# At five norms, GpSimd makes the high and low part of the second weight piece of the product that follows

## The edit

At the five norms (latent attention, two expert layers, two MLPs), the second piece of the product is taken out of the order of ScalarE and VectorE. GpSimd makes its high part with a copy and its low part with a subtraction, as soon as the slot has arrived and TensorE is done with the piece two before it; for the latent attention it also waits until the output sums of the first expert layer have been read. TensorE waits for GpSimd's signal at that piece. The other pieces stay where they were, and the signals that count them leave the pieces of GpSimd out.

```diff
+        by_pool = []
+        nth_split = lambda p: p + 1 - sum(q < p for q in by_pool)
+        second_to_pool = lambda: by_pool.append(len(pieces) + 1)
...
-            TE.wait_ge(S["w_split"], p + 1)
+            if p in by_pool:
+                TE.wait_ge(S["pool_low"], by_pool.index(p) + 1)
+            else:
+                TE.wait_ge(S["w_split"], nth_split(p))
...
+        def left_to_pool(part):
+            assert split_at[part] in by_pool
+            split_at[part] += 1
+
+        def split_pool(k):
+
+            p = by_pool[k]
+            i = pieces[p][0]
+            GE.wait_ge(S[f"weights_in_{i % RING}"], weights_in(i))
+            GE.wait_ge(S[piece_done[p - 2][0]], piece_done[p - 2][1])
+            w = piece(p, big)
+            GE.tensor_copy(high_part(p, w), w).then_inc(S["pool_high"], 1)
+            GE.wait_ge(S["pool_high"], k + 1)
+            GE.tensor_tensor(piece(p, ring_r), w, high_part(p, w).bitcast(F32), ALU.subtract)\
+                .then_inc(S["pool_low"], 1)
...
-            VE.wait_ge(S["w_high"], p + 1)
+            VE.wait_ge(S["w_high"], nth_split(p))
...
         def mlp_pe(L):
             z = z2
             norm_ended_pe(z.sq)
+            second_to_pool()
             split_linear("mlp1", z.h_high, h_low, DC, D_FF, "act", "relu_out", first="x_split",
                 arriving=PAIRS_AFTER_TWO)
...
                 SE.activation(z.h_high[:, part, :], h[:, part, :], ACT.Copy).then_inc(S["norm_high"], 1)
-            split_high()
+            left_to_pool("high")
             for p in range(2, 2 * NF + 2):
...
             norm_split_dve(z.rs, V["ln_mlp"][:, 8 * L:8 * L + 8], h_low, z.h_high)
-            split_low()
+            left_to_pool("low")
             for p in range(2, 2 * NF + 3):
...
             if stage(2):
                 peer_pool(0)
+            if stage(3):
+                GE.wait_ge(S["sums_read"], 4)
+                split_pool(1)
             if stage(4):
                 peer_pool(1)
+            for L in range(DEPTH):
+                if stage(6 + L):
+                    split_pool(3 + L)
```

More of the change, by code:

```diff
@@ L2313, in peer_dve @@
             shifted_norm_dve(z.rs, mod_cols(L, 4), mod_cols(L, 3), h_low, parts_of(h_high))
-            for _ in range(HP // 2 - 1):
+            left_to_pool("low")
+            for _ in range(HP // 2 - 2):
                 split_low()
@@ L2500, in peer_pool @@
         def peer_pool(L):
+            split_pool(2 * L)
             for j in range(NKEY):
```

## The computation

```python
def rmsnorm(x, w):
    xf = x.astype(jnp.float32)
    y = xf * lax.rsqrt(jnp.mean(xf * xf, axis=-1, keepdims=True) + EPS)
    return (y * w.astype(jnp.float32)).astype(x.dtype)
...
        h = rmsnorm(x, norm_mix[layer]) * (1.0 + sc1) + sh1        # first block, each layer
...                                                                # latent attention (layer 1):
    cq, ckv, k_rope = jnp.split(h @ w_in, [MLA_Q_RANK, MLA_Q_RANK + MLA_KV_RANK], axis=-1)
...
        h = rmsnorm(x, norm_ffn[layer]) * (1.0 + sc2) + sh2        # expert layer:
    q = (h @ w_q).astype(f32).reshape(bsz, s, PEER_HEADS, 2, PEER_DKEY // 2)
...
        hn = rmsnorm_2(h, ln_mlp[i])                               # second block, each layer
        h = h + jnp.square(jax.nn.relu(hn @ mlp_w1[i])) @ mlp_w2[i]
```

## Where the time went without the edit

| what | value |
|---|---|
| time, median of 3 runs | 3376.86 us (3371.54 to 3381.0) |
| the profiled execution | 3370.16 us, span 3368.4 us |
| granted TensorE clock, mean | 0.983 |
| TensorE, share of the span busy | 96% |
| VectorE, ScalarE, GpSimd busy | 63%, 52%, 19% |
| chain that ended last, by engine | PE 84%, DVE 7%, ACT 3%, DMA 2%, POOL 2% |
| low part of a 128x2048 piece on VectorE (L502) | 222 in all; the median takes 2.29 us |
| subtraction of 128x1024 on GpSimd (L2504) | 256 in all; the median takes 2.40 us |

### Its profile

How to read it: one execution, slowest core, us unless ns; L and a number is a source line. 1 busy time by engine, 2 the same in 40 slices (tenths; PEclk the granted TensorE clock), 3 DMA queues, 4 the chain that set the end, 5 groups by cost and what they waited for, 6 DMA issues and landing times.

```text
span 3368.4 us, 56032 instructions
## 1 busy us (share of the span) xinstructions
PE 3247.8 (96%) x23252; PEld 2997.1 (89%) x23252; DVE 2115.9 (63%) x3187; ACT 1764.2 (52%) x2691; POOL 635.9 (19%) x260
## 2 busy tenths in 40 slices
PE   6999999999999889999999999999999999999999
PEld 6888999998888789999998886989999979899897
DVE  7755966657776557946655656575655456755554
ACT  4534556654454545566655555455456445555462
POOL 0001986650000005976620000000000000000000
PEclk8979999999999999999999999999999999999999
DMA  7533554458887434544455654423444733244355
GB/s 260 175 126 113 184 177 142 144 178 277 278 274 250 152 112 148 184 160 144 141 193 193 200 191 159 150 104 129 175 148 159 192 124 110 88 175 172 125 177 137
DMA packets 265519, 565.82 MB, mean 168 GB/s; under 512 B 15470, under 2 KB 94002, under 8 KB 264498
## 3 DMA queue, kind: packets, MB, share of 16 engines
q1 hardware_dynamic: 265268, 562.25, 49.5%
HBM read 561.16 MB, written 1.05 MB: 167 GB/s over the span
## 4 chain that ended last, share of the span: by engine, by line
PE 84%; DVE 7%; ACT 3%; DMA 2%; POOL 2%; issue 1%; SPq 0%; DVEq 0%; ACTq 0%
PE ps L403 8%; PE ps L405 8%; PE ps L404 8%; PE ps L2097 7%; PE ps L2098 7%; PE ps L2099 7%; PE ps L2181 7%; PE ps L2182 7%; PE ps L2183 7%; PE ps L2147 3%; PE ps L433 3%; POOL uvr_split L2504 2%; DVE ring_split L502 2%; PE ps L435 2%; PE ps L559 1%
## 5 line engine op out<-in xcount | busy, mean ns | idle before, releaser
L2504 POOL TENSOR_TENSOR uvr_split<-uvr,high_split 128x1024 fp32r<-128x1024 f32 x172 | 423.9, 2468 | 1007.8 <-ACT high_split L2228 1007.8
L2099 PE MATMUL ps<-consts_sb_split,uvr_split 128*128 128x256 f32 x2048 | 570.8, 279 | 0.0
L2228 ACT ACTIVATE high_split<-uvr 128x1024 fp32r<-128x1024 f32 x342 | 361.0, 1056 | 232.7 <-PE ps L2183 175.0
L405 PE MATMUL ps<-uvr_split,ring_split 128*128 128x256 f32 x1680 | 471.2, 281 | 0.0
L502 DVE TENSOR_TENSOR ring_split<-big,high_split 128x2048 fp32r<-128x2048 f32 x111 | 251.8, 2268 | 243.1 <-ACT high_split L494 242.2
L502 DVE TENSOR_TENSOR ring_split<-big,hot_split 128x2048 fp32r<-128x2048 f32 (+2 forms) x111 | 248.6, 2240 | 247.9 <-ACT hot_split L494 247.2
L2098 PE MATMUL ps<-ht_split,high_split 128*128 128x256 f32 x1440 | 403.6, 280 | 0.0
L2182 PE MATMUL ps<-uvr_split,hot_split 128*128 128x512 f32 x1024 | 398.4, 389 | 0.0
L2097 PE MATMUL ps<-consts_sb_split,high_split 128*128 128x256 f32 x1376 | 393.1, 286 | 3.1 <-ACT big L545 1.6
L2099 PEld LDWEIGHTS ps<-consts_sb_split,uvr_split 128*128 128x128 f32 x2048 | 384.9, 188 | 0.0
L405 PEld LDWEIGHTS ps<-uvr_split,ring_split 128*128 128x128 f32 x1680 | 317.6, 189 | 0.0
(11 more groups left out here) (498 smaller groups left out, 8358.3 us busy)
## 6 DMA issues: line engine op xcount, KB each, us to landing
uvr<-peer_uv SPq DMA_DIRECT2D x512, 512.0 KB, 3.6
big<-mlp_w SPq DMA_DIRECT2D x32, 2048.0 KB
big<-w_in SPq DMA_DIRECT2D x26, 2048.0 KB
uvr<-mod_w SPq DMA_DIRECT2D x62, 512.0 KB, 6.4
big<-peer_w_q SPq DMA_DIRECT2D x8, 2048.0 KB
big<-hy_w_in SPq DMA_DIRECT2D x6, 2048.0 KB
big<-mod_w SPq DMA_DIRECT2D x18, 512.0 KB, 5.1
big<-mod_w SPq DMA_DIRECT2D x8, 1024.0 KB
```

The lines of the kernel that those rows point to most:

```text
L405: m = mm(out, wl, x_high[:, k, :], start=False, stop=en)
L2099: return mm(out, w_low, x_high, start=False, stop=stop, **kw)
L2504: GE.tensor_tensor(expert_low(L, j), expert(L, j), expert_high(L, j).bitcast(F32), ALU.subtract)\
```

## Expected

Around each norm the chain through VectorE and ScalarE was taken to bound the kernel. Five delays of about 5.3 us, 26.5 us, less 6.3 us of waits removed, lose 20 us: 3396 us, range 3378 to 3408 us.

## Timing with the edit

New time over old: 1.005, so close to no change.

| | before | after |
|---|---|---|
| median | 3372.38 us (20 runs) | 3388.98 us (20 runs) |
| ratio to before | | 1.005, 95% interval 1.0039 to 1.0062 |
| profiled execution, span | 3368.4 us | 3394.5 us |
| granted TensorE clock, mean of it | 0.983 | 0.978 |

The kernel is 16.6 us slower by the medians. All readings by stretch come from the two profiled executions; that of before is 2.2 us under its median, that of after 7.3 us over.

What follows compares the result with a forecast made beforehand.

Steps and rivals of the forecast that it cites:

- TensorE's waits for the second piece: At the five norms, TensorE waits for the second piece's low part: 6.3 us in all, removable by the change.
- some clock: Behind the gaps at the norms, perhaps some low TensorE clock that the change could also remove; no size given.
- five delays of about 5.3 us: At the five norms, VectorE's norm steps start late behind GpSimd's subtraction: 26.5 us in all.
- the delay: At the first MLP, norm steps start 5.8 us late, or 4.4 us if the subtraction slips in just ahead of them.
- the same order at all five norms: Copy, VectorE's low part of the first piece, GpSimd's subtraction, then norm steps, as at the first MLP.

## Review

### Why the prediction was right

**Direction and main cause.** The prediction said that GpSimd's subtraction and VectorE's norm steps, both reading two operands from SBUF, would exclude each other, and that the norm steps are on the path that sets the end. That is what the kernel paid for: 3388.98 against 3372.38 us. At the first MLP the four norm steps took 5.90 us instead of 1.67, because GpSimd's subtraction had been issued ahead of them. TensorE's waits for the first chunk grew from 11.4 to 34.2 us over the five norms. Two runs isolate it: with GpSimd making only the copy and VectorE the subtraction, the kernel took 0.9984 of before (0.9972 to 0.9996); with GpSimd writing for 5.54 us in place of the subtraction, reading nothing, it took 0.9966 (0.9952 to 0.998), and the norm steps took 1.66 us in spite of it.

The Trainium skill has this rule in its page "SBUF — State Buffer", section "Who interferes with whom": a VectorE instruction with two SBUF inputs contends with a GpSimd instruction that reads SBUF, "not with one that only writes it". The Trainium skill adds in the same page, "SBUF — State Buffer", section "Summary: rules for kernel authors", that the one issued second blocks until the first is done. The traces agree on all three points, with 5.90 us, 1.66 us, and the subtraction of 6.42 us that waited for VectorE first.

**The gain.** The prediction counted 6.3 us of TensorE's waits for the second piece, over the five norms, as all there was to remove, with perhaps some clock. All five went. In the first expert layer this and some clock made up for the whole loss: the norm cost nothing in the end, although TensorE's wait for the first chunk grew by 3.8 us.

**The size of the loss.** Predicted were five delays of about 5.3 us, 26.5 us, and 20 us net. Of the 7 us between the forecast of 3396 us and the 3388.98 us measured, 4.5 are the time of before, which the prediction had from three runs (3376.86 us) and twenty runs put at 3372.38 us; the rest is the loss itself, 16.6 us. The waits for the first chunk grew by 22.8 us, 4.6 us a norm; less the 6.3 us that is 16.5 us, and the medians differ by 16.6 us. That these two agree so well is luck: with the clock the five norms cost 13.6 us in the profiles, and the other 3 us of the medians' difference were not located. The mis-sized term is the delay. At the first MLP it was forecast at 5.8 us and TensorE's wait grew by 4.6 us. Of the 1.2 us, 0.5 are the copy: estimated at 2.4 us, it took 1.89 us, so that VectorE's low part of the first piece and the subtraction behind it came earlier. Another 0.35 us are the subtraction: forecast at 4.7 us, it ended 4.35 us behind that low part, and it took 4.50 us where nothing held it.

**The order of work.** The prediction had the same order at all five norms: copy, VectorE's first low part, subtraction, norm steps. It held at four. At the latent attention the copy held up two tiny VectorE steps, the subtraction was issued before VectorE's low part of the first piece, and this one took 6.48 instead of 2.29 us. TensorE's wait for the first chunk grew by 5.5 us there, the most of the five.

**The clock.** The prediction left it out of its sum, and over the five norms it came out in favour of the change: without a gap ahead of them, the second pieces of the first expert layer and of the latent attention took 5.7 us instead of 7.3 and 7.1 us. Against this, the first piece of the latent attention ran at a mean grant of 0.69 behind a gap of 7.9 us (before: 1.00 behind 2.4 us) and took 8.0 instead of 6.6 us, and that of the second MLP ran at 0.65 behind a gap of 6.8 us and took 8.3 instead of 7.5 us. At the first MLP the gap was 6.8 us as well and the first piece took 7.1 instead of 7.7 us; what makes the two MLPs differ was not found. From the last matmul ahead of the norm to well behind the second piece, the five norms cost 13.6 us in the two profiles, where the waits alone give 16.5.

**What the prediction did not ask.** Moved behind the norm steps, the subtraction no longer holds them, but the kernel was as slow as with the change (ratio 1.0051, 1.0037 to 1.0065). In its profile the waits for the second piece are 11.5 us instead of 6.3, and at the first MLP the second piece ran at a mean grant of 0.77 and took 7.3 instead of 5.7 us; its five norms cost 10.1 us, and about 6 us of its loss lie outside what this profile shows and stay open. The overlap is what the change pays for, but a subtraction of 4.5 us cost as much behind the norm steps.

### What to carry to other kernels

An idle GpSimd is free help beside VectorE's critical steps if its instruction reads nothing from SBUF, or if those steps read at most one operand there; otherwise a long GpSimd instruction that is issued first holds them until it ends, however short they are. Before work is handed over, list what VectorE must do while it runs, and hand over the shorter part that reads less: here the copy alone was worth 0.16%, the copy and the subtraction cost 0.5%. Price a new gap ahead of TensorE with a lower clock behind it too, not with its length alone: behind gaps of 2.1 to 3.0 us a piece of 48 matmuls took 7.2 to 7.3 instead of 5.7 us at three norms of five, and lost nothing at the other two.

### What the runs showed of the hardware

- GpSimd copies 128x2048 float32 into float32r in 1.89 us (ScalarE: 1.92 us), fills as much in 1.81 us, and subtracts it in 4.50 us, twice VectorE's 2.29 us. The last pair agrees with the Trainium skill, page "GPSIMD Engine Reference", section "Elementwise — side-by-side cycle accounting" (4497 and 2293 ns for an addition of 2048 float32).
- A one-operand GpSimd copy holds two-operand VectorE steps as well: two steps of 128x8, which end in less than 0.4 us otherwise, took 1.71 us. A step with one operand in PSUM and one in SBUF took its usual 0.21 us beside the same copy.
- A waiting GpSimd instruction gets its turn between two VectorE instructions, even where the next VectorE instruction is issued before the first has ended (issued at 2554.12, first ended at 2554.20, GpSimd ran next).
